# Gate products of a feed-forward as seven half-size products (Strassen) instead of eight

## What was changed

In each feed-forward the tiles 4 to 15 are taken two at a time. The two gate chunks of a pair are seen as a 2x2 block matrix (two tiles by two halves of the inputs) and the tokens as another (two halves of the inputs by two halves of 256 tokens). Seven products of a 128x512 weight form and a 512x256 token form, each again as three matmuls per block of 128, replace the eight of the plain rule. VectorE builds four combined weight forms for each pair and, once per feed-forward, four combined token forms (from `gained`, the tokens times the norm's gain, written by ScalarE); forms are split into high and low like other operands. Three partial results are copied from PSUM by ScalarE while the bank goes on accumulating, and VectorE adds them up into the two gate tiles. The two up products stay whole. The six half-slots of the split weights become a ring of half chunks: 11 items for each pair (seven forms and four up halves). The order of the chunks in a pair is gate, gate, up, up.

```diff
+FAST_PAIRS = range(2, 8)
+FAST_TILES = range(2 * FAST_PAIRS[0], 2 * FAST_PAIRS[-1] + 2)
+FORMS = 7
+HALF_ITEMS = FORMS + 4
...
         for ft in range(FT):
-            order += [(name + "_gate", ft), (name + "_up", ft)]
+            if ft not in FAST_TILES:
+                order += [(name + "_gate", ft), (name + "_up", ft)]
+            elif ft % 2 == 0:
+                order += [(name + "_gate", ft), (name + "_gate", ft + 1), (name + "_up", ft), (name + "_up", ft + 1)]
...
+        gained = nc.alloc_sbuf_tensor_at("gained", [P, KT, SEQ], F32, offset=ffh_at + 4 * 6 * SEQ)
+        tsum = nc.alloc_sbuf_tensor_at("tsum", [P, 4, KT // 2, SEQ // 2], F32, offset=ffl_at + 4 * 6 * SEQ)
+        th = nc.alloc_sbuf_tensor_at("th", [P, 4, KT // 2, SEQ // 2], F32R, offset=ffh_at + 4 * 14 * SEQ)
+        tl = nc.alloc_sbuf_tensor_at("tl", [P, 4, KT // 2, SEQ // 2], F32R, offset=ffl_at + 4 * 14 * SEQ)
...
+        def ring(name, j, item):
+            first = counts.layer * NCHUNKS + CHUNK[(name + "_gate", FAST_TILES[0])]
+            n = (2 * (first % SLOTS) + HALF_ITEMS * (j - FAST_PAIRS[0]) + item) % (2 * SLOTS)
+            cut = slice((n % 2) * SEQ, (n % 2 + 1) * SEQ)
+            return wh[:, n // 2, cut], wl[:, n // 2, cut]
...
+        def form_source(name, j, f):
+            if f in (0, 1):
+                return chunk_half((name + "_gate", 2 * j), f)
+            if f == 6:
+                return chunk_half((name + "_gate", 2 * j + 1), 1)
+            return {2: sq[:, 1, :], 3: sq[:, 0, :], 4: late_sums[:, 0, :], 5: late_sums[:, 1, :]}[f]
...
+                def fast_product(name, j, f, out, rh, rl, start):
+                    h, l = ring(name, j, f)
+                    if f == 6:
+                        pe.wait_ge(*done("weights_lo", chunk_no((name + "_gate", 2 * j + 1)), layer="all"))
+                    else:
+                        pe.wait_ge(*done("form_lo", name, j, f))
+                    for k in range(KT // 2):
+                        w = slice(k * P, (k + 1) * P)
+                        mm = three(out, h[:, w], l[:, w], rh[:, k, :], rl[:, k, :], start and k == 0,
+                                   k == KT // 2 - 1, skip_group_check=True)
+                    if f == 6:
+                        mm.then_inc(*tick("product", (name + "_gate", 2 * j + 1)))
+                    else:
+                        mm.then_inc(*tick("form_used", name, j, f))
+                def fast_gates(name, j):
+                    first, second = slice(0, SEQ // 2), slice(SEQ // 2, SEQ)
+                    low, high = slice(0, KT // 2), slice(KT // 2, KT)
+                    r = take(("R", name, j), 0)
+                    fast_product(name, j, 0, r[:, first], xh[:, low, first], xl[:, low, first], True)
+                    w = take(("W", name, j), 0)
+                    fast_product(name, j, 1, w[:, first], xh[:, high, first], xl[:, high, first], True)
+                    pe.wait_ge(*done("tokens_lo", name, 1))
+                    pe.wait_ge(*done("kept", name, j, "s1"))
+                    fast_product(name, j, 2, r[:, first], th[:, 1], tl[:, 1], False)
+                    q = take(("Q", name, j), 1)
+                    pe.wait_ge(*done("tokens_lo", name, 0))
+                    fast_product(name, j, 3, q[:, second], th[:, 0], tl[:, 0], True)
+                    pe.wait_ge(*done("kept", name, j, "u2"))
+                    pe.wait_ge(*done("tokens_lo", name, 2))
+                    fast_product(name, j, 4, r[:, first], th[:, 2], tl[:, 2], False)
+                    pe.wait_ge(*done("kept", name, j, "p5"))
+                    fast_product(name, j, 5, q[:, second], xh[:, high, second], xl[:, high, second], False)
+                    pe.wait_ge(*done("kept", name, j, "u3"))
+                    pe.wait_ge(*done("tokens_lo", name, 3))
+                    fast_product(name, j, 6, r[:, first], th[:, 3], tl[:, 3], False)
+                def fast_up(name, ft):
+                    key = (name + "_up", ft)
+                    out = take(key, 0)
+                    pe.wait_ge(*done("up_half_lo", name, ft))
+                    for k in range(KT):
+                        if k == KT // 2:
+                            mm.then_inc(*tick("up_half_used", name, ft))
+                            pe.wait_ge(*done("weights_lo", chunk_no(key), layer="all"))
+                        h, l = ring(name, ft // 2, FORMS + 2 * (ft % 2) + k // (KT // 2))
+                        w = slice(k % (KT // 2) * P, (k % (KT // 2) + 1) * P)
+                        mm = three(out[:], h[:, w], l[:, w], xh[:, k, :], xl[:, k, :], k == 0, k == KT - 1)
+                    mm.then_inc(*tick("product", key))
...
+                def item_free(name, j, item):
+                    if item >= 6:
+                        act.wait_ge(*done("form_used", name, j, item - 6))
+                    elif j == FAST_PAIRS[0]:
+                        before, key = EVERY[chunk_no((name + "_gate", 2 * j)) - SLOTS + item // 2]
+                        act.wait_ge(*done("product", key, layer=before))
+                    elif item == 0:
+                        act.wait_ge(*done("form_used", name, j - 1, 5))
+                    elif item == 1:
+                        act.wait_ge(*done("product", (name + "_gate", 2 * j - 1)))
+                    elif item % 2 == 0:
+                        act.wait_ge(*done("up_half_used", name, 2 * j - 2 + (item - 2) // 2))
+                    else:
+                        act.wait_ge(*done("product", (name + "_up", 2 * j - 2 + (item - 2) // 2)))
+                def form_high(name, j, f):
+                    c = chunk_no((name + "_gate", 2 * j + (f == 6)))
+                    if f in (0, 1, 6):
+                        act.wait_ge(raw_full[c % SLOTS], 16 * (c // SLOTS + 1))
+                    elif f == 5:
+                        act.wait_ge(*done("weights_lo", c, layer="all"))
+                    else:
+                        act.wait_ge(*done("form_sum", name, j, f))
+                    item_free(name, j, f)
+                    nc.scalar.activation(ring(name, j, f)[0], form_source(name, j, f),
+                                         ACT.Copy).then_inc(*tick("form_hi", name, j, f))
+                def up_high(name, ft, half):
+                    c = chunk_no((name + "_up", ft))
+                    item = FORMS + 2 * (ft % 2) + half
+                    act.wait_ge(raw_full[c % SLOTS], 16 * (c // SLOTS + 1))
+                    item_free(name, ft // 2, item)
+                    nc.scalar.activation(ring(name, ft // 2, item)[0], chunk_half((name + "_up", ft), half),
+                                         ACT.Copy).then_inc(*tick("up_hi", name, ft, half))
+                def keep_part(name, j, which, f, bank, cut, to):
+                    act.wait_ge(*done("form_used", name, j, f))
+                    nc.scalar.activation(to, bank_of((bank, name, j))[:, cut], ACT.Copy).then_inc(
+                        *tick("kept", name, j, which))
...
+                def hidden_high(name, ft):
+                    act.wait_ge(*done("h", name, ft))
+                    nc.scalar.activation(ffh[:, ft, :], fu[:, ft % 2, :], ACT.Copy).then_inc(*tick("h_hi", name, ft))
+                def fast_pair(name, j):
+                    first, second = slice(0, SEQ // 2), slice(SEQ // 2, SEQ)
+                    after = CHUNK[(name + "_up", 2 * j + 1)] + 1
+                    more = j + 1 in FAST_PAIRS
+                    form_high(name, j, 4)
+                    form_high(name, j, 5)
+                    keep_part(name, j, "s1", 0, "R", first, fg[:, 0, first])
+                    form_high(name, j, 6)
+                    hidden_high(name, 2 * j - 1)
+                    up_high(name, 2 * j, 0)
+                    keep_part(name, j, "u2", 2, "R", first, fg[:, 0, second])
+                    up_high(name, 2 * j, 1)
+                    keep_part(name, j, "p5", 3, "Q", second, fg[:, 1, second])
+                    up_high(name, 2 * j + 1, 0)
+                    keep_part(name, j, "u3", 4, "R", first, fg[:, 1, first])
+                    up_high(name, 2 * j + 1, 1)
+                    gate_silu(name, 2 * j)
+                    if more:
+                        form_high(name, j + 1, 0)
+                        form_high(name, j + 1, 1)
+                    else:
+                        at["hi"] = counts.layer * NCHUNKS + after
+                        split(after)
+                    gate_silu(name, 2 * j + 1)
+                    if more:
+                        form_high(name, j + 1, 2)
+                        form_high(name, j + 1, 3)
+                    else:
+                        split(after + 1)
+                    hidden_high(name, 2 * j)
...
+                        if ft == 0:
+                            for k in range(KT):
+                                nc.scalar.activation(gained[:, k, :], x[:, k, :], ACT.Identity, bias=0.0,
```

(188 more changed lines are left out.)

## The program it belongs to

```python
def rms_norm(x, gain):
    xf = x.astype(jnp.float32)
    xf = xf * lax.rsqrt(jnp.mean(xf * xf, axis=-1, keepdims=True) + EPS)
    return (xf * gain.astype(jnp.float32)).astype(x.dtype)

def swiglu(h, w_gate, w_up, w_down):
    return (jax.nn.silu(h @ w_gate) * (h @ w_up)) @ w_down
...
    for i in range(DEPTH):
        x = x + 0.5 * swiglu(rms_norm(x, ffn1_norm[i]), ffn1_w_gate[i], ffn1_w_up[i], ffn1_w_down[i])
        x = x + hybrid_mixer(rms_norm(x, mix_norm[i]), i, w_in[i], w_out[i], rel_bias, lb_all[i],
...
        x = x + 0.5 * swiglu(rms_norm(x, ffn2_norm[i]), ffn2_w_gate[i], ffn2_w_up[i], ffn2_w_down[i])
        gate = jax.nn.sigmoid(rms_norm(x, ple_norm[i]) @ ple_w_gate[i])
        x = x + gate * rms_norm(p[i] @ ple_w_proj[i], ple_post_norm[i])
```

## Where the time went without the edit

| what | value |
|---|---|
| time, median of 3 runs | 2232.32 us (2232.31 to 2233.48) |
| profiled execution: time, span | 2233.51 us, 2231.7 us |
| TensorE matmul busy | 2217.1 us, 99%, 11660 instructions |
| TensorE weight load busy | 1761.1 us, 79% |
| VectorE busy | 1188.9 us, 53% |
| ScalarE busy | 922.3 us, 41% |
| GpSimd busy | 158.1 us, 7% |
| granted TensorE clock | 0.999 |

### Its profile

The page is one execution under the profiler, slowest core; times in us unless marked ns, Lnnn a source line. Parts: engine busy times, 40 slices in busy tenths (PEclk is TensorE's granted clock), DMA queues, the critical chain, the costliest instruction groups (busy, mean ns, idle before and its releaser), DMA issues. The chain is left out here.

```text
span 2231.7 us, 29389 instructions
## 1 busy us (share of the span) xinstructions
PE 2217.1 (99%) x11660; PEld 1761.1 (79%) x11660; DVE 1188.9 (53%) x1944; ACT 922.3 (41%) x1528; POOL 158.1 (7%) x155
## 2 busy tenths in 40 slices
PE   9999999999999999999999999999999999999999
PEld 7888888876667888888888888878776678888887
DVE  6444433577785444433664444346787764444336
ACT  5322222545784322223552232235567752232234
POOL 0000000034111000000000000001431210000000
PEclk9999999999999999999999999999999999999999
DMA  5323334312112322333222233343121132233332
GB/s 200 133 95 97 94 95 142 128 64 77 55 37 90 104 95 95 100 104 100 95 95 95 97 101 88 103 150 117 58 70 52 43 102 95 99 100 101 96 99 83
DMA packets 69282, 214.42 MB, mean 96 GB/s; under 512 B 8175, under 2 KB 15343, under 8 KB 69146
## 3 DMA queue, kind: packets, MB, share of 16 engines
q1 hardware_dynamic: 60452, 191.10, 27.1%
q10 hardware_dynamic: 8694, 21.45, 2.9%
HBM read 208.30 MB, written 5.40 MB: 96 GB/s over the span
## 5 line engine op out<-in xcount | busy, mean ns | idle before, releaser
L548 PE MATMUL main<-xh,wh 128*128 128x512 f32 x1896 | 755.5, 398 | 2.9 <-DVE wl L2189 1.2
L550 PE MATMUL main<-xh,wl 128*128 128x512 f32 x1896 | 739.6, 390 | 0.0
L549 PE MATMUL main<-xl,wh 128*128 128x512 f32 x1896 | 739.5, 390 | 0.0
L1622 DVE TENSOR_TENSOR wl<-raw,wh 128x1024 fp32r<-128x1024 f32 (+2 forms) x336 | 403.8, 1203 | 354.3 <-ACT wh L1076 353.3
L1076 ACT ACTIVATE wh<-raw 128x1024 fp32r<-128x1024 f32 (+1 forms) x370 | 375.8, 1017 | 450.9 <-PE main L550 423.7
L548 PEld LDWEIGHTS main<-xh,wh 128*128 128x128 f32 x1896 | 356.4, 188 | 95.9 <-issue 16.6
L550 PEld LDWEIGHTS main<-xh,wl 128*128 128x128 f32 x1896 | 356.4, 188 | 75.8
L549 PEld LDWEIGHTS main<-xl,wh 128*128 128x128 f32 x1896 | 356.7, 188 | 74.5 <-issue 3.8
L548 PE MATMUL main<-ffh,wh 128*128 128x512 f32 x704 | 273.9, 389 | 0.0
L549 PE MATMUL main<-ffl,wh 128*128 128x512 f32 x704 | 273.9, 389 | 0.0
L550 PE MATMUL main<-ffh,wl 128*128 128x512 f32 x704 | 273.9, 389 | 0.0
(11 more groups left out here) (284 smaller groups left out, 2170.2 us busy)
## 6 DMA issues: line engine op xcount, KB each, us to landing
raw<-in_ffn_gate SPq DMA_DIRECT2D x87, 512.0 KB, 3.5
raw<-in_ffn_up SPq DMA_DIRECT2D x87, 512.0 KB, 3.5
raw<-in_ffn_down SPq DMA_DIRECT2D x64, 448.0 KB, 3.3
raw<-in_w_in_t SPq DMA_DIRECT2D x40, 512.0 KB, 3.5
raw<-in_ffn_down SPq DMA_DIRECT2D x32, 512.0 KB, 3.5
raw<-in_wout SPq DMA_DIRECT2D x24, 384.0 KB, 3.1
w<-in_cmp_w ACTq DMA_DIRECT2D x16, 512.0 KB, 4.6
raw<-in_ple_gate SPq DMA_DIRECT2D x16, 512.0 KB, 3.3
```

The lines of the kernel that those rows point to most:

```text
L548: nc.tensor.matmul(out, lh, rh, start=start, stop=False, **kw)
L549: nc.tensor.matmul(out, lh, rl, start=False, stop=False, **kw)
L550: return nc.tensor.matmul(out, ll, rh, start=False, stop=stop, **kw)
L1622: nc.vector.tensor_tensor(wl[:, c % SLOTS, 0:n], raw[:, c % SLOTS, 0:n], wh[:, c % SLOTS, 0:n], ALU.subtract).then_inc(*tick("weights_lo", ...
```

## A guess before measuring

The prediction took TensorE, busy 99% of the span, to bound the kernel. From 2232.3 us it took off 25 for the pairs and added 5 for stalls, giving 2212 us, within 2202 to 2240.

## On the chip

Change in run time: +0.73%.

| | before | after |
|---|---|---|
| time, median | 2232.77 us (2232.05 to 2233.48, 6 runs) | 2248.91 us (2247.54 to 2251.57, 6 runs) |
| ratio to before, 95% interval | | 1.0073 (1.0062 to 1.0083) |
| span of the profiled execution | 2231.7 us | 2247.7 us |
| granted TensorE clock | 0.999 | 0.994 |

A forecast was written before the change was run, and what follows sets the result against it.

The forecast's parts named there:

- The saving of the pairs: Gate tile pairs on TensorE: 9.6 to 10.1 us instead of 10.9, saving 0.8 to 1.3 each, about 25 over 24 pairs.
- Half of the 512-column pitch, 0.114 us: Gate products on TensorE: half of 0.227 us, set beside the 0.12 us seen in score matmuls; pair 9.6 to 10.1 us.
- I take 5 us off in all for stalls: Tiles ahead of the first fast pair: token sums and ScalarE copies crowd them, costing 5 us in all.
- the eight VectorE passes: Token sums ahead of the first fast pair: eight passes of about 1.2 us each, crowding the tiles there.
- The rival named: Steady pairs: late second gate chunk, VectorE's work and ScalarE round trips loop at 22.5 us, ending at 2250 us; slower 0.18.
- 17 in 20.7: VectorE in a fast pair: about 17 us of work in a pair of some 20.7 us.

## Looking back

### Why the prediction was wrong

The main cause of the slowdown: the token preparation of each feed-forward (eight ScalarE copies, four VectorE sums, then four high and four low parts) was packed into the first three tiles, in the queues that also split the weights of the next tiles. TensorE ran out of split weights, and its clock fell behind the holes. Put alone into the old kernel, with no half-size product at all, the preparation cost 19.6 us (2251.8 instead of 2232.2 us); the change as a whole cost 16.1 us (2248.9 instead of 2232.8 us).

- **The saving of the pairs: right, at the low end.** The prediction read 0.12 us for a 256-column matmul from attention scores, gave 0.8 to 1.3 us for a pair and took 25 us for 24 pairs. Measured: pitch 0.120 us, 0.8 us a pair, 19 us. Half of the 512-column pitch, 0.114 us, was not reached, so the seven products for eight, an eighth fewer by count, gave 7% (10.1 instead of 10.9 us).
- **The step that failed: "I take 5 us off in all for stalls" in the tiles ahead of the first fast pair.** The preparation put alone into the old kernel cost 19.6 us, not 5. All stalls of the change came to about 35 us: 16.3 us of holes ahead of the first pairs, 8.9 us inside them, and some 10 us of stretched pitch beyond that of the kernel before. The prediction named the eight VectorE passes and the ScalarE copies that crowd these tiles, but gave the 5 us without adding them up against the time there. A plain tile lasts 10.9 us and took VectorE half of the 10.4 us of two tiles, 5.2 us. Tile 1 got 4 x 1.2 us on top, which makes 10.0 us; in each layer's first feed-forward it has, as before, also the chain of small logarithms, about 2.6 us (42.8 to 45.4 us in the trace after), which makes 12.6. Tile 2 got four low parts and two weight sums, 6 us, which makes 11.2. In the first feed-forwards that is more than a tile for two tiles running, in a scheme that splits weights only two chunks ahead; in the second ones only tile 2 is over, and the hole ahead of tile 3 is 1.8 us instead of 5.3. And busy time is only the floor: VectorE also waited 4.03 us (1.65 before) for a weight copy of ScalarE, which had eight copies of its own in front.
- **A second, separate step was missed: order in the first pair.** ScalarE's copy of the first partial result waits behind high parts of forms whose sums VectorE makes only after the last plain up product. Without the token preparation (with plain quarters of the tokens in place of the sums), TensorE's hole of 2.26 us in each first pair stayed, and that kernel gained 6.2 us (2226.0 us) instead of 19. Making the sums of these forms earlier, with nothing else changed, took the change from 2248.9 to 2240.1 us.
- **The clock was left out.** A hole was priced at its length. In the trace after, the 5.3 us hole was followed by matmuls every 0.43 us instead of 0.227 for 5.5 us, and the 2.3 us hole by 0.21 instead of 0.12 for some 3 us; the granted clock of those 5 us windows was 0.62 and 0.74. This is the lower of the two levels, 1.2 GHz, for part of the window; five such stretches added 9.8 us to the 25.3 us of holes.
- **The rival named was the wrong one, near the right time.** The prediction's other side, 2250 us, was a loop in the steady pairs, in which VectorE waits for a late weight chunk. VectorE did wait for such chunks, 9.7 us in all at 14 of 24 places, but TensorE did not wait in turn: the steady pairs ran at 0.120 us a matmul without a hole, and VectorE was busy for 15.6 us in a pair of 21.0 us, where the prediction had 17 in 20.7. That the time came out near 2250 us does not bear that rival out.
- **What settles it.** Moving only the small logarithms and the next weight split ahead of the token sums changed nothing (2248.1 us): the hole ahead of tile 3's gate went, and others came at its up product and at the first pair. With six plain tiles ahead of the first pair instead of four, the preparation spread over them, the late sums made early and four pairs in a feed-forward instead of six, the kernel took 2220.6 us, 12.2 us less than before, and its 16 pairs should save 16 x 0.8 = 12.8 us. The half-size products were sound; the place of their preparation was not. Left open: whether all six pairs could keep their saving, how much the spread, the order and the smaller number of pairs each gave, and whether ScalarE's or VectorE's share of the preparation weighs more. No run parts the two; in the trace, at the first hole, VectorE's sums put the weight split off by 4.7 us and the wait for ScalarE by 2.4.

### What to carry to other kernels

A cost paid once at the head of a stage is not to be averaged over the stage: add up, for each engine and for each tile there, what it already does and what is new, with its waits for the other engine, and hold that against the time of the tile and the depth of the prefetch. In queues that run in order, work not needed until later must stand behind or be spread around the work that feeds the bottleneck engine, and where it exceeds the tile's time, putting one piece first only moves the hole, as it did here in the one order that was tried. Price a hole of TensorE as its length plus the slow stretch that can follow it, and look for that stretch in the granted clock, since the busy share does not show it.

### What the runs showed of the hardware

- At the upper clock level matmuls with a fresh weight load each came every 0.227 us with 512 columns and every 0.120 us with 256: twice the shorter pitch is 0.013 us more than the longer one, so halving the columns did not halve the time. At the lower level they came every 0.426 and 0.213 us, an exact half. The Trainium skill (TensorE: Matmul & The Clock Gate, section Back-to-back issue gap) gives N / 1.2 ns for the lower level, which is 427 and 213 ns, and the trace agrees. For the upper level the Trainium skill (same section) gives N / 2.4 + 2.5 ns, 216 and 109 ns, as the gap of an isolated matmul, and about 131 ns at 512 columns for a sustained stream with weight loads. The trace's stream has 227 and 120 ns, 11 ns above the formula in both cases and far above the 131, so here the measured pitch decides.
- The granted clock fell not only behind the hole of 5.3 us (0.62 from 50 to 55 us) but also behind that of 2.3 us in an otherwise dense stream of matmuls (0.74 from 65 to 70 us). Behind the holes of 1.8 and 1.7 us it stayed at 1.00 (740 to 760 us). Behind the 2.4 us hole of a second feed-forward it was 0.66 in the first layer (760 to 765 us) and stayed at 1.00 in the second layer (1875 to 1885 us), so the length of a hole alone did not decide it.
